# A transformer block pair: in the recurrent layer, the next head's queries and a key tile moved into the end of a head, four output tiles in four banks, a meta block of 128 rows

**Profile.** How to read it: one execution, slowest core, us unless ns; L and a number is a source line. 1 busy time by engine, 2 the same in 40 slices (tenths; PEclk the granted TensorE clock), 3 DMA queues, 4 the chain that set the end, 5 groups by cost and what they waited for, 6 DMA issues and landing times.

```text
span 1657.0 us, 25454 instructions
## 1 busy us (share of the span) xinstructions
PE 1570.1 (95%) x9712; PEld 1390.3 (84%) x9712; DVE 760.9 (46%) x1523; ACT 550.9 (33%) x970; POOL 607.7 (37%) x485
## 2 busy tenths in 40 slices
PE   5888989898999899999999999899999999999996
PEld 5767878787877799999999999797788779778885
DVE  5825566566657752233323311423722642362255
ACT  2443434343433432323223222322432342243233
POOL 2373222222244334434443445233433243333322
PEclk9999999999999899999999999799999999999998
DMA  8141111111125222222222222122121122212112
GB/s 344 77 153 66 62 51 51 51 51 51 51 102 203 77 77 99 79 79 98 101 76 101 76 102 76 51 77 77 51 101 60 53 89 76 76 51 89 63 51 76
DMA packets 22745, 140.67 MB, mean 85 GB/s; under 512 B 3248, under 2 KB 3248, under 8 KB 6448
## 3 DMA queue, kind: packets, MB, share of 16 engines
q1 hardware_dynamic: 18752, 131.08, 21.9%
q10 hardware_dynamic: 3952, 9.00, 1.5%
HBM read 137.98 MB, written 2.10 MB: 85 GB/s over the span
## 4 chain that ended last, share of the span: by engine, by line
PE 57%; issue 26%; POOL 11%; DVE 4%; ACT 1%; POOLq 0%; DVEq 0%; ACTq 0%
PE lin L381 50%; POOL w_lo L327 11%; PE aux L882 3%; PE aux L854 2%; DVE mix L1630 1%; PE aux L840 1%; PE aux L458 0%; DVE squares L1648 0%; PE aux L810 0%; DVE squares L1620 0%; PE aux L415 0%; PE aux L842 0%; DVE tmp L1569 0%; ACT squares L1093 0%; DVE residual L1673 0%
## 5 line engine op out<-in xcount | busy, mean ns | idle before, releaser
L327 POOL TENSOR_TENSOR w_lo<-w_raw,w_hi 128x512 fp32r<-128x512 f32 x460 | 604.0, 1345 | 1030.6 <-ACT w_hi L369 1030.6
L381 PE MATMUL lin<-x_hi,w_hi 128*128 128x512 f32 (+2 forms) x2088 | 573.9, 328 | 10.1 <-DVE x_lo L1435 4.2
L381 PE MATMUL lin<-x_lo,w_hi 128*128 128x512 f32 (+2 forms) x2088 | 567.4, 326 | 0.0
L381 PE MATMUL lin<-x_hi,w_lo 128*128 128x512 f32 (+2 forms) x2088 | 566.3, 325 | 0.0
L381 PEld LDWEIGHTS lin<-x_hi,w_hi 128*128 128x128 f32 x2088 | 351.1, 191 | 41.2 <-issue 5.4
L381 PEld LDWEIGHTS lin<-x_hi,w_lo 128*128 128x128 f32 x2088 | 350.3, 191 | 32.0
L381 PEld LDWEIGHTS lin<-x_lo,w_hi 128*128 128x128 f32 x2088 | 350.4, 191 | 28.1
L369 ACT ACTIVATE w_hi<-w_raw 128x1024 fp32r<-128x1024 f32 x230 | 229.9, 1050 | 140.0 <-PE lin L381 130.9
L962 ACT ACTIVATE prob<-prob,neg_max 128x31 f32<-128x31 f32 (+6 forms) x128 | 60.1, 471 | 137.3 <-DVE neg_max L1340 137.3
L1460 DVE TENSOR_TENSOR conv_in<-conv_c_gate,lin 128x272 f32<-128x272 f32 (+1 forms) x30 | 11.5, 426 | 189.4 <-PE lin L381 189.4
L381 PE MATMUL lin<-mix,w_hi 128*128 128x512 f32 x256 | 81.9, 401 | 10.1 <-DVE mix L1630 6.7
(11 more groups left out here) (325 smaller groups left out, 1970.7 us busy)
## 6 DMA issues: line engine op xcount, KB each, us to landing
w_raw<-wstream SPq DMA_DIRECT2D x115, 1024.0 KB, 4.8
ada_shift_scale<-w_ada SPq DMA_DIRECT2D x8, 1024.0 KB, 18.8
ada_gate<-w_ada_gate ACTq DMA_DIRECT2D x4, 1024.0 KB, 5.8
residual<-x_t SPq DMA_DIRECT2D x1, 2048.0 KB, 8.5
residual<-x_t ACTq DMA_DIRECT2D x1, 2048.0 KB, 8.6
out_t<-residual ACTq DMA_DIRECT2D x8, 256.0 KB, 2.1
small_inputs<-smalls ACTq DMA_DIRECT2D x1, 537.0 KB, 3.3
residual<-meta_t ACTq DMA_DIRECT2D x1, 64.0 KB, 11.1
```

The costliest lines, as they stand in the source:

```text
L327: eng.tensor_tensor(wlo[h][:, cols], raw[h][:, cols], whi[h][:, cols].bitcast(F32), ALU.subtract).then_inc(s_lo, 1)
L381: ins = t.matmul(o, w[half][:, c0:c0 + P], x(k, t0, cnt), start=(n == 0), stop=(n == 3 * kts - 1))
```

**Starting point.**

| what | value |
|---|---|
| median of 3 runs | 1659.19 us |
| profiled execution, its own time | 1658.77 us |
| span of its profile | 1657.0 us |
| TensorE busy | 1570.1 us, 95% |
| VectorE, ScalarE, GpSimd busy | 760.9, 550.9, 607.7 us |
| from 1047 us to 1657 us (mLSTM): TensorE busy | 579.27 of 610.00 us |
| first head, 1047 to 1200 us: TensorE busy, granted clock | 144.17 of 153.00 us, 0.95 |
| second head, 1200 to 1351 us | 147.58 of 151.00 us, 1.00 |

**Computes.**

```python
proj = u @ w_in
q, k, v, o, z, g = split(proj)              # o, z: 512 columns per head; g: gates
logf = log_sigmoid(g[..., N_HEADS:]); b = cumsum(logf)
log_d = where(causal, b[t] - b[s] + logi[s], -inf)
d = exp(log_d - m_row)
s = (q @ k.T) * d * DK ** -0.5
h = (s @ v) / maximum(abs(s.sum(-1)), exp(-m_row))
h = h * rsqrt(mean(h * h) + eps) * head_norm_w
h = h * sigmoid(o) * silu(z)
out = x + h @ w_out                         # then a final rms norm
```

**Modification.** The stream of weights has each head's query chunk ahead of the previous head's output chunks. TensorE runs the next head's row broadcast ahead of tile 14, its queries after tile 15, and its first key tile after the output tiles. The last head is written out behind a loop over three. The first four output tiles have a bank each and run their first three row blocks before the fourth. The fifth block of the transposed values goes to the second bank of `lin[0]`. The meta block's operands have 128 rows, of which 112 of the decayed scores are zero; VectorE fills them once, ahead of the gate rows. The final norm's squares and adds are done for the last head alone. Left out of the diff: the same moves in the order of ScalarE's chunk splits, the removed lines, and an unused last chunk that is no longer loaded.

```diff
+
+        def v_bank(j):
+            return aux[j] if j < 4 else lin[0][:, 1, :]
+
+        def out_bank(j):
+            return lin[j % 2][:, j // 2 % 2, :]
...
+            def head_projections(ii, tiles):
+                for j in tiles:
+                    c, g = divmod(j, 2)
+                    ready = None if g else rows_ready(START["mlstm"] + c, 2, ii, 10)
+                    eng.wait_ge(s_ml_out, ii * 16 + (j - 1))
+                    if c == 1:
+                        eng.wait_ge(s_mlo_out, ii * 8 + (g - 1 + CREDIT))
+                    if j < 8:
+                        ins = group(eng, c % 2, g * P, 256, KD, lin_outs(g, TB2), x_hi, x_lo, before=ready)
+                    else:
+                        ins = group(eng, c % 2, g * P, 256, KD, lin_outs(g, TB1), x_hi_real, x_lo_real, before=ready)
+                    ins.then_inc(s_chunk if g else s_ml, 1)
...
+            def head_queries(chunk, ii):
+
+                for g in range(2):
+                    if chunk:
+                        eng.wait_ge(s_ml_out, ii * 16 + (15 + g))
+                    group(eng, chunk % 2, g * P, 256, KD, lin_outs(g, TB1), x_hi_real, x_lo_real,
+                          before=None if g else rows_ready(START["mlstm"] + chunk, 2, ii, 10)).then_inc(s_chunk if g else s_ml, 1)
+
+            def head_rows(head):
 
                 eng.wait_ge(s_rows, 1)
-                eng.wait_ge(s_head_row, ii + 1)
-                eng.wait_ge(s_hn_out, ii + 1)
+                eng.wait_ge(s_head_row, head + 1)
...
+            def head(ii, last):
+                head_projections(ii, (3, 4, 5))
+
+                eng.wait_ge(s_hn_out, ii + 1)
...
                 eng.wait_ge(s_ml_out, ii * 16 + 8)
                 for j, (s0, ln) in enumerate(STILES):
-                    if j >= 4:
-                        eng.wait_ge(s_vlo2, ii * NST + (j - 3))
-                    else:
-                        eng.wait_ge(s_st_out, ii * NST + NST)
+                    eng.wait_ge(s_st_out, ii * NST + NST)
                     for vt in range(4):
-                        ins = eng.transpose(aux[j % 4][0:ln, P * vt:P * vt + P], v_T[:, vt, s0:s0 + ln], ident[:])
+                        ins = eng.transpose(v_bank(j)[0:ln, P * vt:P * vt + P], v_T[:, vt, s0:s0 + ln], ident[:])
                     ins.then_inc(s_vtr, 1)
-                projections(range(5, 6))
+                head_projections(ii, (10, 11))
...
                         if x == 0:
-                            terms = [(ones_r[0:ln, :], att_hi), (ones_r[0:ln, :], att_lo)]
+                            terms = [(ones_r[:], att_hi), (ones_r[:], att_lo)]
                         else:
-                            terms = [(v_hi[0:ln, j, fs], att_hi), (v_hi[0:ln, j, fs], att_lo), (v_lo[0:ln, j, fs], att_hi)]
+                            terms = [(v_hi[:, j, fs], att_hi), (v_hi[:, j, fs], att_lo), (v_lo[:, j, fs], att_hi)]
                         for p, (w, a_part) in enumerate(terms):
-                            ins = eng.matmul(h_bank(x)[:, t0:T1], w, a_part[0:ln, j, t0:T1],
+                            ins = eng.matmul(h_bank(x)[:, t0:T1], w, a_part[:, j, t0:T1],
                                              start=(j == 0 and p == 0), stop=(j == NST - 1 and p == len(terms) - 1))
                     ins.then_inc(s_h, 1)
...
-                projections(range(6, 7), after_first=lambda: norm_total_pe(eng, hn, TB1, 4, ii))
+                head_projections(ii, (12,))
+                norm_total_pe(eng, hn, TB1, 4, ii)
+                head_projections(ii, (13,))
                 norm_spread_pe(eng, hn, TB1, ii)
-                projections(range(7, 8))
+                if not last:
+                    head_rows(ii + 1)
+                head_projections(ii, (14, 15))
+
+                out = 8 if last else 9
+                if not last:
+                    head_queries(8, ii)
 
                 def out_tile(j, ks=None, before=None):
-                    return group(eng, (j // 4) % 2, (j % 4) * P, 512, 4, lin_outs(j % 2, TB1), lambda k, t0, n: ghi[:, k, t0:t0 + n],
+                    return group(eng, (out + j // 4) % 2, (j % 4) * P, 512, 4, [(out_bank(j), TB1[0])], lambda k, t0, n: ghi[:, k, t0:t0 + n],
                                  lambda k, t0, n: glo[:, k, t0:t0 + n], ks, before)
-                first_rows = rows_ready(START["mlstm"] + 8, 1, ii, 10, lambda k: eng.wait_ge(s_glo, ii * 4 + (k + 1)))
-                for j in range(2):
-                    eng.wait_ge(s_ml_out, ii * 16 + (15 + j))
-                    out_tile(j, range(3), first_rows)
-                for j in range(2):
-                    out_tile(j, range(3, 4), first_rows).then_inc(s_mlo_tile, 1)
-                for j in range(2, KD):
-                    ready = rows_ready(START["mlstm"] + 9, 1, ii, 10) if j == 4 else None
-                    eng.wait_ge(s_mlo_out, ii * 8 + (j - 1 + CREDIT))
-                    out_tile(j, before=ready).then_inc(s_chunk if j % 4 == 3 else s_mlo_tile, 1)
-            norm_total_pe(eng, n4, TB1, KD, LH - 1)
+                first_rows = rows_ready(START["mlstm"] + out, 1, ii, 10, lambda k: eng.wait_ge(s_glo, ii * 4 + (k + 1)))
+                for j in range(4):
+                    if j < 2:
+                        eng.wait_ge(s_ml_out, ii * 16 + ((15 if last else 17) + j))
+                    out_tile(j, range(3), None if j else first_rows)
+                for j in range(4):
+                    out_tile(j, range(3, 4), None if j else first_rows).then_inc(s_chunk if j == 3 else s_mlo_tile, 1)
+                for j in range(4, KD):
+                    ready = rows_ready(START["mlstm"] + out + 1, 1, ii, 10) if j == 4 else None
+                    eng.wait_ge(s_mlo_out, ii * 8 + (j - 3 + CREDIT))
+                    out_tile(j, before=ready).then_inc(s_chunk if j == 7 else s_mlo_tile, 1)
+                if not last:
+                    head_projections(ii + 1, (2,))
+
+            head_queries(0, 0)
+            head_projections(0, (2,))
+            head_rows(0)
+            with eng.bass.Fori(0, LH - 1, 1, engines=[eng.engine]) as ii:
+                head(ii, False)
+            head(LH - 1, True)
...
+                if not last:
+                    head_floor(ii + 1)
+                    chunk_lands_and_splits(eng, START["mlstm"] + 10, ii, 10)
+                    head_decays(ii + 1)
+                    chunk_lands_and_splits(eng, START["mlstm"] + 11, ii, 10)
+
+            chunk_lands_and_splits(eng, START["mlstm"] + 1)
+            head_floor(0)
+            head_decays(0)
+            with eng.bass.Fori(0, LH - 1, 1, engines=[eng.engine]) as ii:
+                head(ii, False)
+            head(LH - 1, True)
+            for k in range(KD):
+                eng.wait_ge(s_mlo_out, (LH - 1) * 8 + (k + 1 + CREDIT))
+                if k >= 2:
+                    eng.wait_ge(n4.added, max(k - 2, 1))
+                act(sq[:, k % 2, 0:T1], res[:, k, META:T2], ACT.Square).then_inc(n4.squared, 1)
...
             own.up(copy(ones_r[:], ones[:]))
+            for block in (v_hi[:, 0, :], v_lo[:, 0, :], att_hi[:, 0, :], att_lo[:, 0, :]):
+                own.up(ts(block, ones[:, 0:1].to_broadcast([P, T1]), 0.0, None, ALU.mult))
             eng.wait_ge(n3.spread, 1)
             for b, t0, n in TB2:
                 own.up(copy(u_rstd[:, t0:t0 + n], aux[2 + b][:, 0:n]))
...
+            def head_row_of(head):
+                ts(head_row[0:LH, :], ones[0:LH, :], ident[0:LH, bass.ds(head, 1)], None, ALU.mult).then_inc(s_head_row, 1)
+
+            def head_queries(first, head):
+
+                for g in range(2):
+                    if g:
+                        eng.wait_ge(s_chunk, first + 1)
+                    else:
+                        eng.wait_ge(s_ml, head * 8 + 1)
+                    tt(qk[:, g, 0:T1], u_rstd[:, META:T2], lin[g][:, 0, :], ALU.mult).then_inc(s_ml_out, 1)
+                eng.wait_ge(s_bc, head + 1)
+                copy(neg_m[:], aux[0][:])
+                ln = STILES[0][1]
+                copy(ucur[0:ln, 0:1], aux[3][0:ln, U_COL:U_COL + 1])
+                copy(ucur[:, 1:], aux[3][:, U_COL + 1:U_COL + NST]).then_inc(s_bc_dve, 1)
+                eng.wait_ge(s_bc_dve, head + 1)
+                for j, (s0, ln, t0) in enumerate(KBLOCKS):
+                    if j:
+                        ins = tt(att[:, j, t0:t0 + P], neg_m[:, t0:t0 + P], mask[:], ALU.add)
+                ins.then_inc(s_masked, 1)
...
@@ -1609,6 +1655,8 @@
                 for x in range(1, 5):
                     eng.wait_ge(s_h, ii * 5 + (x + 1))
                     tt(v_T[:, x - 1, 0:T1], h_bank(x)[:], rden[:], ALU.mult).then_inc(s_h_out, 1)
+                if not last:
+                    head_row_of(ii + 1)
                 for k in range(4):
                     norm_add_dve(eng, hn, k, T1, 4, ii)
...
                 low_g(3)
+                if not last:
+                    head_queries(ii * 10 + (START["mlstm"] + 8), ii + 1)
```

(75 more changed lines are left out.)

**Estimate beforehand.** The prediction took the recurrent layer to be bound by TensorE. Its terms, 5.0 + 2.3 + 3.6 + 10 - 1.5 = 19.4 us, less about 1 us, gave 1641 us, with a range of 1633 to 1652 us.

**After the run.** Run time went down by 1.2%.

The changed kernel takes 1639.35 us, the median of 5 runs (1637.92 to 1647.09), against 1659.62 us of 5 runs before: the ratio is 0.9876, with a 95% interval of 0.9859 to 0.9893. That is 20.3 us less, where 18 us less than the 1659.19 us known at the time was forecast.

A forecast was written before the change was run, and what follows sets the result against it.

The forecast's parts named there:

- The queries at the end of a head: Three of four heads: 48 query matmuls between last z tile and output tiles remove 5.0 us of the low-part wait.
- The next head's row broadcast ahead of z tile 14: Three heads: it pushes TensorE behind VectorE's chain, so three 0.8 us waits for z tile copies go, 2.3 us.
- Bank five was to take all 3.6 us: Transposes, each head: a bank for the fifth block removes the 0.9 us wait for a transposed bank, 3.6 us in all.
- The change of height, from 16 to 128 rows and back: Five passes over the values: about 0.3 us per change of height, 2.5 us a head, 10 us; least certain term.
- The first head was to gain nothing: First head: key tile waits for the first query tile's copy; with four zero fills, the wait grows some 1.5 us.
- The last 1 us of the sum: Last head: about 1 us taken off the gain because this head is now code of its own.
- A slower kernel, 1672 us: First output chunk's low parts some 8 us late in three heads, nothing from row height: 1672 us; chance of slower 0.02.

**Why the prediction was right, and which of its terms were off.**

**The main cause of the 20.3 us.** The forecast was 1641 us, the result is 1639.35 us against 1659.62 us before. The gain comes from waits of TensorE that went, and from matmuls that got shorter. From the first head's scores to the last head's, TensorE sat idle for 10.27 of 438.17 us before and for none of 422.74 us after. From the scores of one head to those of the next, the kernel before needed 145.15 us with TensorE's granted clock at 1.00, and 146.5 us with one fall of it to its lower level; the changed one needs 140.39 us with a fall in it. Three parts of the change make this, and each was measured:

- The new order (the next head's queries and a key tile at the end of a head) with the four output banks alone took 1652.66 us against 1660.99 us, 8.6 us less.
- The meta block's matmuls at 128 rows alone took 1654.09 us against 1660.99 us, 6.6 us less by the ratio.
- Bank five (the fifth block of transposed values in a PSUM bank of its own) gives 1.1 us a head inside the changed kernel. Alone it gave nothing measurable, as told below.

**The queries at the end of a head were to take away 5.0 us of the wait for the third low part of the gated output, and 2.3 us of the wait for the last z tiles' copy; in the last head both were to stay.** This held. Before, each head waited 1.7 us and 0.8 us; after, only the last head does, 1.9 us and 0.5 us. By the starts of the matmuls the stops cost a little more than the listed idle time: between two steady starts lie 0.235 us, while before 1.17 us lay ahead of the first output matmul and 2.06 us ahead of the one that used the third row block. That is 0.94 and 1.83 us lost, 8.3 us in three heads instead of 7.3 us.

**The next head's row broadcast ahead of z tile 14 was to push TensorE behind VectorE's chain.** The wait went, but the place isn't what matters. With the broadcast behind tile 15 the kernel took 1640.41 us, and no wait came back. The next query tile needs the bank of tile 14, and the broadcast delays that query tile by the same 3.0 us at either place.

**Bank five was to take all 3.6 us of the wait at the transposes.** In the changed kernel it does, and more: from the end of tile 9 to the start of tile 10 it took 3.28 us before and 2.18 us after, so 1.1 us a head and 4.4 us in all. The step says nothing of the clock, though. Alone the bank took 1660.32 us against 1660.99 us; its profiled run shows the 4.4 us won and 6.2 us given back at a lower granted clock behind the row broadcasts. With ten small matmuls of each broadcast moved one tile back as well, the kernel took 1655.01 us.

**The change of height, from 16 to 128 rows and back, was to cost 2.5 us a head, 10 us in all.** The mechanism was right and the size wasn't: it is 1.76 us a head, 7.0 us. The estimate read 0.54 us for the two matmuls ahead of a pass's first block, took all but 0.22 us of it for the height, as much again for the way out, and then took off too little for the start of a new bank. The timeline of the changed kernel shows what stays when all blocks have 128 rows:

```profile
1292.78 0.56 PE L888 MATMUL aux<-att_T_hi,mix 128*128 128x128 f32 x2
1293.18 0.40 PE L888 MATMUL aux<-att_T_lo,mix 128*128 128x512 f32 x1
1293.41 0.62 PE L888 MATMUL aux<-att_T_hi,mix 128*128 128x512 f32 x2
1293.87 0.39 PE L888 MATMUL aux<-att_T_lo,mix 128*128 128x512 f32 x1
```

The two matmuls still hold TensorE for 0.40 us (1292.78 to 1293.18): the change to 16 rows cost 0.14 us of the 0.54. On the way back, the pair that led from 16 rows to 128 took 0.66 us before (from 1143.21 to the next start at 1143.87 us) and 0.46 us here. Together that is 0.34 us a pass, and five passes give the 1.7 us. The Trainium skill's page TensorEngine Tiling (Array Packing), section Key Properties, says that changing the tiling mode drains TensorE. The trace agrees in that each change of height has a price, 0.14 and 0.20 us; that 16 rows against 128 are a change of that mode is not shown here.

**The first head was to gain nothing, and to wait some 1.5 us longer.** Half of the reason held. The key tile waited for the first query tile's copy, 0.70 us of VectorE. The four fills hardly count, since most of their time falls where VectorE would wait for the norm's matmuls in any case: they delayed the gate rows by 0.4 us at most, and in two of the kernels that have them VectorE still waited 0.4 and 0.7 us behind them. The wait of TensorE was 5.4 us before and 5.9 us after. In the other kernels with the fills it was 6.4, 6.6 and 6.7 us, in those without them 5.3, 5.6 and 6.3 us. So the term's 1.5 us is not what was measured: the changed kernel's own profile shows 0.5 us, and the wait differs by 1 us between kernels for other reasons.

**What the sum left out: the four output banks.** The forecast gave them no term. With two banks in the new order the distance between heads is 142.19 us and not 140.39 us, because the copy of the first output tile stands behind the next head's mask adds on VectorE. The four banks hide this. Without them the new order would have lost 5.4 us of its gain in three heads. This is read from the distances: the whole kernel took 1645.1 us, and its ratio to before, 0.9893, lies within the noise of the changed kernel's 0.9876.

**What the sum left out: the clock.** The last 1 us of the sum was put down to code of its own for the last head, and no run shows such a cost. What runs show is the granted clock. In the changed kernel it falls behind the row broadcast of every head, in the kernel before in two of the three heads after the first. A window of the changed kernel behind such a broadcast, as window, length, TensorE busy (matmuls), granted clock, share and GB/s of the DMA:

```profile
1315.00:1320.00 5.00, 5.00 (x16) 0.66 0.00 0
```

Eight matmuls there start 0.42 us apart and not 0.235 us, about 1.5 us a fall. The first distance between heads shrank by 3.2 us only, where the others shrank by 6.1 us. That is the clock, and not a new wait: before, the first distance had no fall and the others had one each of 1.4 us, and after, the first has one that is 1.6 us longer than the others'.

**A slower kernel, 1672 us, was the case in which the first output chunk's low parts come 8 us late in three heads.** This didn't happen: no wait of TensorE in the recurrent layer after ends with GpSimd. The figure is 1659.2 us and 24 us, less the 10.9 us of the waits; with the 2.5 us that the same sum takes off for the first and the last head it would be about 1675 us.

The forecast came within 2 us partly by luck: terms that were too small (7.3 us for 8.3, 3.6 us for 4.4) and terms that were left out (the four banks, the clock) met one that was 3 us too large.

**What to carry to other kernels.**

Filling a wait on TensorE with work that is ready gives back what lies between the starts of the matmuls (8.3 us here, where the listed idle time was 7.3 us), so measure the distance between starts and not the idle time alone. When the filler also feeds other engines, ask what their added work is placed ahead of: here a copy slid behind mask adds, and more PSUM banks hid it. Price a change of matmul height as the difference between two whole transitions, since a part of the time stays when the height does (0.40 us of the 0.54 us here); and after taking a wait away, look at the granted clock once more before you count the gain.

**What the runs showed of the hardware that was not expected.**

**The granted clock falls with TensorE busy by its records.** It fell to its lower level, 1.2 GHz of 2.4, behind 1.91 us of matmuls on 4 rows and 1.10 us of one-column matmuls, with no idle time in the windows (5.00 of 5.00 us busy, granted clock 0.66). How often and how long differed. Of the three heads after the first, it fell in two before, at about 1.4 us each, in one with the 128 rows alone, and in all three with bank five alone, which lost 3.1 us in the second head. All three kernels have the same broadcast. The Trainium skill's page TensorE: Matmul & The Clock Gate, section What's actually happening, says that a gate sets the clock by how busy the array has been lately, to half or full speed; the starts of 0.42 and 0.235 us agree with two such levels. With the one-column matmuls moved behind the next tile, bank five's kernel had one fall in place of three and took 1655.01 us in place of 1660.32 us. Which property of the small matmuls counts wasn't tried, and neither was why the falls differ between heads and kernels.

**VectorE's adds take five times as long while GpSimd subtracts.** The four mask adds of a head took 0.90 us in the kernel before, ahead of GpSimd's low parts:

```profile
1219.39 0.90 DVE L1582 TENSOR_TENSOR att_T<-neg_m,mask 128x128 f32<-128x128 f32 x4
1220.17 5.04 POOL L327 TENSOR_TENSOR w_lo<-w_raw,w_hi 128x512 fp32r<-128x512 f32 x4 [6.83 <-ACT w_hi L369]
```

After, from the second head on, they fall together with the low parts and take 5.04 us. In the first head of the same kernel GpSimd is idle, and they take 0.90 us.

```profile
1339.40 5.20 POOL L325 TENSOR_TENSOR w_lo<-w_raw,w_hi 128x512 fp32r<-128x512 f32 x4 [2.71 <-ACT w_hi L366]
...
1339.71 5.04 DVE L1611 TENSOR_TENSOR att_T<-neg_m,mask 128x128 f32<-128x128 f32 x4
```

Each add then takes about as long as one subtraction (5.04 us for four, against 5.20 us), and the subtractions are hardly slower than before (5.04 us for four). The Trainium skill's page SBUF — State Buffer, section Who interferes with whom, says that a tensor_tensor of VectorE with both inputs in SBUF contends with GpSimd for a shared pair of ports that one of them holds for a whole instruction. The rows agree: 0.90 us against 5.04 us for the same four adds. In the kernel with two output banks the adds took 5.02 us, and the first output tile's copy began right behind them.
